# Tokens of all four tiles in PSUM, three banks and a new order for the second pass of a hybrid conv, retention and expert block

### What does this kernel compute?

```python
def peer(xn, w_q, sub_keys, u_tab, v_tab):        # xn: 512 kept tokens x 1024, blocks of 256
        q = (xb @ w_q).reshape(PEER_BLOCK, 8, 2, 128)
        s = jnp.einsum("thpd,hpkd->thpk", q, sub_keys)
        s_top, i_top = lax.top_k(s, 16)
        ...
        c_top, c_idx = lax.top_k(cand.reshape(PEER_BLOCK, 8, 256), 16)
        expert = ia * 128 + ib
        gate = jax.nn.softmax(c_top, axis=-1)
        u = jnp.take(u_tab, expert, axis=0)        # 16 rows of 1024 floats per token and head
        act = jax.nn.gelu(jnp.einsum("thkd,td->thk", u, xb))
        return jnp.einsum("thk,thkd->td", gate * act, jnp.take(v_tab, expert, axis=0))

# ahead of it, for the residual stream h (16 meta tokens and 512 tokens):
z = rmsnorm(h) @ w_in            # a, b, q, k, v, g, gate_c, gate_r
merged = sigmoid(gate_c) * conv_module(a, b, ...) + sigmoid(gate_r) * retention(q, k, v, g, ...)
h = h + merged @ w_out
h = h + peer(rmsnorm(h), w_q, sub_keys, peer_u, peer_v)
y = rmsnorm(h)
```

### What does the change do?

The queries and scores of heads 0 and 1 for tile 1 are computed right behind those of tile 0, ahead of heads 2 and 3, and all six steps stand before the loop over groups instead of four. The normed tokens of tiles 0 and 1 are copied to the PSUM tile token_rows too (banks 5 and 6), as those of tiles 2 and 3 were, and every dot reads them there. Units of the second pass rotate over banks 2, 3 and 4 instead of 2 to 6. Their order is changed and pauses are added. VectorE's norm of tile 1 stands after the second dot, its history copy after the last dot of group 0, and it does 24 taps in a group instead of 20. The last group's rows are added by column half instead of by row, but for the last four.

```diff
--- before.py
+++ after.py
@@ -63,8 +63,8 @@
 
 
 FIRST, REST = range(NA), range(NA, NT)
-HEAD_STEPS = [(0, 0), (1, 0), (2, NA), (3, NA), (0, 1), (1, 1)] + [(h, NA) for h in range(4, PH)]
-FRONT_STEPS = 4
+HEAD_STEPS = [(0, 0), (1, 0), (0, 1), (1, 1), (2, NA), (3, NA)] + [(h, NA) for h in range(4, PH)]
+FRONT_STEPS = 6
 
 
 def first_units():
@@ -139,20 +139,20 @@
         return [("dve", "scale_o", h, i) for i in REST]
 
     units += inner(0) + inner(1) + [("v2", 1, 2, "act", 7)] + outer(0) + [("v2", 1, 3, "act", 7)] + scaled(0) + outer(1)
-    units += inner(2) + [("g", 1, 2, "dve", 7)] + scaled(1) + inner(3) + [("g", 1, 3, "dve", 7)] + outer(2) + outer(3)
-    units += [("gr", 0, 2, "act", 7)] + scaled(2) + scaled(3) + [("gr", 0, 3, "act", 7)]
+    units += inner(2) + scaled(1) + [("g", 1, 2, "dve", 7)] + inner(3) + [("g", 1, 3, "dve", 7)] + outer(2)
+    units += [("gr", 0, 2, "act", 7)] + scaled(2) + outer(3) + [("gr", 0, 3, "act", 7)] + scaled(3)
     units += [("oT", t, 0, "act", 0.35) for t in REST] + [("gr", 1, 2, "act", 7)] + [("oT", t, 1, "act", 0.35) for t in REST]
     units += [("gr", 1, 3, "act", 7)] + [("gc", n, t, "act", 7) for n in range(2) for t in REST]
-    units += [("mean2", 0, 0, "dve", 2), ("act", "square_c", 0, 0)]
-    units += [("rp", 0, t, "dve", 7) for t in REST]
-    units += [("var2", 0, 0, "act", 2), ("dve", "scale_c", 0, 0), ("act", "gate_c", 0, 0), ("dve", "gate_c", 0, 0)]
-    units += [("rp", 1, t, "dve", 7) for t in REST]
+    units += [("mean2", 0, 0, "dve", 2), ("rp", 0, 2, "dve", 7), ("rp", 0, 3, "dve", 7), ("act", "square_c", 0, 0)]
+    units += [("rp", 1, 2, "dve", 7), ("var2", 0, 0, "act", 2), ("dve", "scale_c", 0, 0), ("rp", 1, 3, "dve", 7), ("pause", 6)]
+    units += [("act", "gate_c", 0, 0), ("dve", "gate_c", 0, 0), ("pause", 8)]
     units += [("cp", n, t, "dve", 4) for t in REST for n in range(2)]
     units += [("pause", 8)] + [("mT", 2, i, "act", 0.35) for i in range(2)] + [("wo", 0, 2, "dve", 7)]
-    units += [("mT", 3, i, "act", 0.35) for i in range(2)] + [("wo", 0, 3, "dve", 7), ("wo", 1, 2, "dve", 7)]
-    units += [("act", "rms", 2, 0), ("dve", "norm", 2, 0), ("wo", 1, 3, "dve", 7), ("act", "rms", 3, 0), ("dve", "norm", 3, 0)]
-    units += [("pause", 6)] + [("zT", 2, i, "act", 0.35) for i in range(2)]
-    units += [("pause", 7)] + [("zT", 3, i, "act", 0.35) for i in range(2)]
+    units += [("mT", 3, i, "act", 0.35) for i in range(2)] + [("wo", 0, 3, "dve", 7)] + [("wo", 1, t, "dve", 7) for t in REST]
+    for t, after in ((2, 7), (3, 5)):
+        units += [("pause", 5), ("act", "rms", t, 0), ("dve", "norm", t, 0), ("pause", after - 5)]
+    for t in REST:
+        units += [("pause", 7)] + [("zT", t, i, "act", 0.35) for i in range(2)]
     for hp in range(2 * PH + 1):
         if hp < 2 * PH:
             units += [("wq", hp, 0, "act", 3.7)]
@@ -198,13 +198,14 @@
 
 
     plan, holder, count, turn = {}, {}, {"act": 0, "dve": 0, "scaled": 0}, 0
+    tokens_normed = first_units().index(("zT", 0, 0, "act"))
     conv_ends = first_units().index(("var", 0, 0, "act"))
     rest = [step[2:6] for step in background() if step[1] == "unit"]
     for n, (stage, i, j, owner) in enumerate(first_units() + rest):
         beside = n >= len(first_units())
         if beside and n == len(first_units()):
             turn = 0
-        bank = 2 + turn % (3 if stage in ("wq", "s") else BANKS - 3) if beside else turn % (FRONT_BANKS if n <= conv_ends else BANKS - 1 if stage in ("zT", "wqA", "sA") else BANKS)
+        bank = 2 + turn % 3 if beside else turn % (FRONT_BANKS if n <= conv_ends or n >= tokens_normed else BANKS)
         turn += 1
         count[owner] += 1
         plan[stage, i, j] = (n, bank, holder.get(bank), (owner, count[owner]))
@@ -946,6 +947,7 @@
 
                 group = GROUPS - 1
                 pe.wait_ge(lhs_ready, group * 4 + (i + 1))
+                group_rows = []
                 for c in range(4):
                     k = 4 * i + c
                     if k < SLOTS:
@@ -954,8 +956,14 @@
                     else:
                         pe.wait_ge(u_in[k - SLOTS], (GROUPS * TOP // SLOTS + 1) * 16)
                         rows = u_ring[:, k - SLOTS, :]
+                    if i == LAST_ORDER[-1]:
+                        for n in range(2):
+                            nc.tensor.matmul(y[n][32 * c:32 * c + 32, :], lhs_w[:, k, :], rows[:, n * N:(n + 1) * N], start=False, stop=False)
+                    group_rows.append((c, k, rows))
+                if i != LAST_ORDER[-1]:
                     for n in range(2):
-                        nc.tensor.matmul(y[n][32 * c:32 * c + 32, :], lhs_w[:, k, :], rows[:, n * N:(n + 1) * N], start=False, stop=False)
+                        for c, k, rows in group_rows:
+                            nc.tensor.matmul(y[n][32 * c:32 * c + 32, :], lhs_w[:, k, :], rows[:, n * N:(n + 1) * N], start=False, stop=False)
 
             def close_sum():
                 for n in range(2):
@@ -1245,22 +1253,37 @@
                 wait_emptied(act, "sA", h, t)
                 act.sem_inc(scores_ready, 1)
 
+            def place_rows(t):
+
+                act.wait_ge(xn2_ready, t + 1)
+                if t == 0:
+                    for before in plan["before the rows"]:
+                        wait_emptied(act, *before)
+                else:
+
+                    act.wait_ge(u_used, SLOTS + t * PH * TOP)
+                A(token_rows, xn2[:, t, :], ACT.Copy).then_inc(rows_placed, 1)
+
             for n in range(2):
                 keep_queries(n)
                 keep_scores(n)
+            place_rows(0)
             softmax(0)
             act_step_beside("act", "rms", 1, 0)
             for i in range(2):
                 act_step_beside("unit", "zT", 1, i)
+            def tanh(group):
+                act.wait_ge(arg_ready, group + 1)
+                A(small["th"], small["arg"], ACT.Tanh, scale=float(np.sqrt(2 / np.pi))).then_inc(tanh_ready, 1)
+
             for n in range(2, FRONT_STEPS):
+                if n == FRONT_STEPS - 1:
+                    softmax(1)
+                    tanh(0)
                 keep_queries(n)
                 if n > 2:
                     keep_scores(n - 1)
             keep_scores(FRONT_STEPS - 1)
-
-            def tanh(group):
-                act.wait_ge(arg_ready, group + 1)
-                A(small["th"], small["arg"], ACT.Tanh, scale=float(np.sqrt(2 / np.pi))).then_inc(tanh_ready, 1)
 
             def keep_weights(group):
 
@@ -1302,36 +1325,22 @@
                 act.wait_ge(fin_step, NT + 1)
                 A(stat[:, 59:60], stat[:, at + 1:at + 2], ACT.Sqrt, bias=stat[:, 58:59]).then_inc(fin_ssq, 1)
 
-            def place_rows(t):
-
-                act.wait_ge(xn2_ready, t + 1)
-                if t == NA:
-                    for before in plan["before the rows"]:
-                        wait_emptied(act, *before)
-                else:
-
-                    act.wait_ge(u_used, SLOTS + t * PH * TOP)
-                A(token_rows, xn2[:, t, :], ACT.Copy).then_inc(rows_placed, 1)
-
             def act_beside(place):
                 for at, kind, stage, i, j, owner in steps_beside:
                     if at == place and (kind == "act" or owner == "act" or stage in ("q2", "k2", "g")):
                         act_step_beside(kind, stage, i, j)
 
             for h in range(GROUPS + 1):
-                if h == NA * PH - 1:
-                    place_rows(NA)
-                if h % PH == 0 and NA < h // PH < NT:
+                if h % PH == 0 and 0 < h // PH < NT:
                     place_rows(h // PH)
                 if h > 0:
                     keep_weights(h - 1)
                     for k in range(TOP):
                         place_weight(k)
                 for group in routed_in(h):
-                    softmax(group)
+                    if h > 0:
+                        softmax(group)
                 act_beside(h * QUARTERS)
-                if h == 0:
-                    tanh(h)
                 act_beside(h * QUARTERS + 1)
                 if 0 < h < GROUPS:
                     tanh(h)
@@ -1665,24 +1674,23 @@
             dve.wait_ge(iota_set, 1)
             for _ in route(0):
                 pass
-            for n in range(2):
-                dve_step_beside("unit", "wo", n, 1)
+            dve_step_beside("unit", "wo", 0, 1)
             second_route = route(1)
             some(second_route, 8)
-            dve_step_beside("dve", "norm", 1, 0)
-            dve.wait_ge(conv_done, CT)
-            link(nc.vector.tensor_copy(h_a[:, :, 0:TAPS - 1], h_a[:, :, TA:TA + TAPS - 1]))
-            dve.sem_inc(h_moved, 1)
+            dve_step_beside("unit", "wo", 1, 1)
+
+            def move_history():
+
+                dve.wait_ge(conv_done, CT)
+                link(nc.vector.tensor_copy(h_a[:, :, 0:TAPS - 1], h_a[:, :, TA:TA + TAPS - 1]))
+                dve.sem_inc(h_moved, 1)
 
             def dot(group, k):
 
                 t = group // PH
```

(16 more changed lines are left out.)

### What does the profiler show before the change?

The page is one execution under the profiler, slowest core; times in us unless marked ns, Lnnn a source line. Parts: engine busy times, 40 slices in busy tenths (PEclk is TensorE's granted clock), DMA queues, the critical chain, the costliest instruction groups (busy, mean ns, idle before and its releaser), DMA issues.

```text
span 1800.4 us, 16393 instructions
## 1 busy us (share of the span) xinstructions
PE 1116.4 (62%) x4884; PEld 574.3 (32%) x4884; DVE 1223.1 (68%) x2941; ACT 357.6 (20%) x998; POOL 1159.0 (64%) x1053
## 2 busy tenths in 40 slices
PE   6998997778686668686664454555433333343335
PEld 6975745655442223232222222222100001000001
DVE  3764116856898997767766676777777777777552
ACT  5443302220111322031112111211100112001001
POOL 5672302576776777766757777677777777777774
PEclk9998998898898888798787767766656666666556
DMA  7441615999999999999989999999999999999998
GB/s 282 147 181 47 256 54 172 346 399 411 413 400 412 388 390 360 412 346 386 409 336 406 409 409 397 409 410 410 409 405 407 401 404 408 404 406 403 400 409 312
DMA packets 159449, 637.56 MB, mean 354 GB/s; under 512 B 18288, under 2 KB 19184, under 8 KB 153472
## 3 DMA queue, kind: packets, MB, share of 16 engines
q0 software_dynamic: 147456, 536.94, 75.8%
q1 hardware_dynamic: 11904, 99.57, 14.0%
HBM read 634.34 MB, written 2.10 MB: 353 GB/s over the span
## 4 chain that ended last, share of the span: by engine, by line
DMA 27%; PE 24%; POOL 22%; DVE 13%; issue 10%; ACT 2%; SPq 1%; DVEq 0%; POOLq 0%; ACTq 0%
DMA arena<-in_peer_v,arena 13%; DMA arena<-in_peer_u,arena 13%; POOL arena L1799 11%; POOL arena L1789 11%; PE bank L610 8%; PE bank L940 6%; DVE arena L1685 6%; PE bank L669 6%; PE token_rows L610 3%; DVE arena L1416 1%; PE bank L958 1%; DVE token_rows L1416 1%; DMA w_whole<-in_w_halves 1%; ACT arena L1274 1%; PE bank L619 0%
## 5 line engine op out<-in xcount | busy, mean ns | idle before, releaser
L940 PE MATMUL bank<-arena 128*32 128x512 f32 x1984 | 388.0, 923 | 610.0 <-DMA arena<-in_peer_v,arena 559.5
L1789 POOL DMA_INDIRECT arena<-in_peer_u,arena x512 | 525.6, 1027 | 259.9 <-issue 134.5
L1799 POOL DMA_INDIRECT arena<-in_peer_v,arena x496 | 507.8, 1024 | 270.2 <-PE bank L940 136.5
L1685 DVE CUSTOM_DVE_ANT_0 arena<-arena,token_rows 128x1024 bf16<-128x1024 f32 x256 | 312.5, 1221 | 169.8 <-DMA arena<-in_peer_u,arena 164.8
L1685 DVE CUSTOM_DVE_ANT_0 arena<-arena 128x1024 bf16<-128x1024 f32 x256 | 313.7, 1225 | 140.2 <-DMA arena<-in_peer_u,arena 133.9
L610 PE MATMUL bank<-arena 128*128 128x256 f32 (+3 forms) x1146 | 343.7, 454 | 5.6 <-DVE arena L1472 3.4
L940 PEld LDWEIGHTS bank<-arena 128*32 128x32 f32 x1984 | 76.0, 144 | 811.7 <-issue 742.6
L610 PEld LDWEIGHTS bank<-arena 128*128 128x128 f32 (+1 forms) x1146 | 212.2, 200 | 156.7 <-issue 135.7
L1771 POOL TENSOR_TENSOR w_low<-w_whole,w_high 128x2048 fp32r<-128x2048 f32 x24 | 110.3, 4601 | 88.4 <-ACT w_high L1034 88.4
L610 PE MATMUL token_rows<-arena 128*128 128x512 f32 (+1 forms) x398 | 148.9, 531 | 27.4 <-DVE arena L1536 17.8
L1263 ACT ACTIVATE arena<-arena 128x16 f32<-128x16 f32 x32 | 6.9, 216 | 594.1 <-DVEq L1702 594.1
(11 more groups left out here) (193 smaller groups left out, 1108.5 us busy)
## 6 DMA issues: line engine op xcount, KB each, us to landing
arena<-in_w_in SPq DMA_DIRECT2D x12, 2048.0 KB, 10.4
w_whole<-in_w_in SPq DMA_DIRECT2D x8, 2048.0 KB, 7.5
arena<-in_peer_wq SPq DMA_DIRECT2D x8, 2048.0 KB, 10.4
arena<-in_ret_proj SPq DMA_DIRECT2D x4, 2048.0 KB, 10.9
arena<-in_w_out SPq DMA_DIRECT2D x4, 2048.0 KB, 13.7
arena<-in_peer_u,arena POOLq DMA_INDIRECT x512, 9.1
arena<-in_peer_v,arena POOLq DMA_INDIRECT x512, 9.0
w_whole<-in_w_halves SPq DMA_DIRECT2D x3, 2048.0 KB, 12.6
```

The lines of the kernel that those rows point to most:

```text
L940: last = nc.tensor.matmul(y[n][32 * c:32 * c + 32, :], lhs_w[:, k, :], v_ring[:, k % SLOTS, n * N:(n + 1) * N], start=False, stop=False)
L1685: nc.vector.tensor_tensor_reduce(out=junk, in0=u_ring[:, k % SLOTS, :], in1=rows, scale=1.0, scalar=0.0, op0=ALU.mult, op1=ALU.add, accum_ ...
L1789: nc.gpsimd.indirect_dma_start(u_ring[:, k % SLOTS, :], None, peer_u, bass.IndirectOffsetOnAxis(experts[:, at:at + 1], 0)).then_inc(u_in[k ...
L1799: nc.gpsimd.indirect_dma_start(v_ring[:, k % SLOTS, :], None, peer_v, bass.IndirectOffsetOnAxis(turned_e[:, at:at + 1], 0)).then_inc(v_in[ ...
```

### How fast was the old version?

| | |
|---|---|
| median of 3 runs | 1800.49 us |
| profiled execution, its own time | 1802.22 us |
| its span | 1800.4 us |
| PE, DVE, ACT, POOL busy | 62%, 68%, 20%, 64% |
| DMA, mean over the span | 354 GB/s, 637.56 MB |
| gathers (software queue) | 536.94 MB |
| mean granted TensorE clock | 0.782 |

### What did the forecast say?

The gathers were taken to bound the kernel from about 340 us on, so only stretches with unfed DMA engines could give time back: 1800 - 8 + 3 + 3 - 1 - 2, so 1795 us, range 1777 to 1812 us.

### What happened to the run time?

Run time stayed within half a per cent, up by 0.32%.

The changed kernel takes 1808.01 us (median of 20 runs, 1803.77 to 1817.44), the kernel before 1804.41 us beside it. The ratio is 1.0032 with a 95% interval of 1.002 to 1.0045: slower by about 6 us by that ratio, by 3.6 us between the two medians, where 5 us faster was forecast. 1808 us lies in the range of 1777 to 1812 us, and "within 1%" was the likeliest case, but the sign was wrong.

What follows compares the result with a forecast made beforehand.

Steps and rivals of the forecast that it cites:

- within 1%: Whole kernel: the case that its time stays within 1% of the kernel before; chance 0.70.
- The new pauses give back 8 us: Second pass: rms and channel gates a visit behind what they read close most gaps at 920 and 820 us; minus 8 us.
- that at 760 us: Dip at 760 to 780 us (286 GB/s), after the close of a tile: expected to stay.
- The dots gain nothing, the PSUM tokens are worth under 2 us: VectorE's dots: 1,225 ns with both operands in SBUF, 1,221 ns with tokens in PSUM; worth under 2 us.
- Three banks, the row copy and the denser taps cost 3 us: Three banks instead of five, a row copy at group 8, 24 taps a group instead of 20: about 3 us more.
- the strongest way to a slower kernel: Groups 5 to 12: PE waits in order for VectorE's scaling steps with three banks, v gathers starve; 1815 us.
- The front is plus 3, net: Before the loop: earlier weight load minus 9 us, later first add_rows some 20 us on PE, much hidden; net plus 3.
- The changed last rows give 1: End of the kernel: the changed adding of the last group's rows saves 1 us.

### Why the prediction missed the sign

The forecast was 5 us faster; the kernel became 0.32% (about 6 us) slower. The main cause is the new order of the second pass with its pauses and its denser taps. Order and pauses were to give back 8 us and the taps to cost a part of 3; together they cost 0.47%, about 8 us. That was measured with the tokens in SBUF and five banks on both sides: with the new front, the old order and 20 taps the ratio to the kernel before was 0.9981 (0.9959 to 1.0003), with the new order, the pauses and 24 taps 1.0028 (1.0009 to 1.0047). The two largest effects, three banks and the tokens in PSUM, are two sides of one trade, as the copy takes two of the five banks; together they moved the ratio only from 1.0028 to 1.0032. Four parts make up the result, each from two runs that differ in it:

| part | ratios | effect |
|---|---|---|
| new front (and the last group's rows) | 1 to 0.9981 | -0.19%, not told from nought |
| new order, pauses, 24 taps | 0.9981 to 1.0028 | +0.47%, 8 us |
| five banks to three | 1.0028 to 1.0105 | +0.77%, 14 us |
| tokens of tiles 0 and 1 in PSUM | 1.0105 to 1.0032 | -0.73%, -13 us |

The last two sizes are rough. They share the run at 1.0105, which was executed four times (interval 1.007 to 1.0141); by the medians they are 8 and -10 us. The parts were measured in this sequence only, so another sequence might share them out otherwise. That 1808 us fell into the range of 1777 to 1812 us was luck: the last two parts were each forecast some 11 us too small (by the ratios), in opposite directions, and cancelled.

- **"The new pauses give back 8 us": the step that failed for the sign.** The gap at 920 us closed (263 to 412 GB/s), that at 820 us too (360 to 406), and that at 760 us, which was expected to stay, as well (286 to 406). What failed is counting only gaps that close. With order, pauses and taps alone moved, the stretches from 700 to 800 and from 900 to 1000 us rose from 383 and 369 to 411 and 403 GB/s, but those from 600 to 700 and from 800 to 900 us fell as much, from 381 and 404 to 349 and 375 GB/s, and those from 500 to 600 and from 1000 to 1100 us fell from 411 and 407 to 396 and 394. One of the gaps is cp standing a single place behind the gate that it needs (7.4 us of TensorE's wait). How much of the plus 8 us is the taps is open: with the old order and 24 taps the ratio was 1.0 (0.9984 to 1.0016). Against that run the new order and the pauses still cost 0.28%, some 5 us, with intervals that touch, and gave nothing back.
- **"The dots gain nothing, the PSUM tokens are worth under 2 us": wrong, a term of some 13 us.** The dot takes 1221 ns from PSUM and 1225 ns from SBUF, and that was read rightly, but the price was looked for on VectorE. It falls on GpSimd. With both operands in SBUF a dot holds up an issue that begins inside it: with three banks and the tokens in SBUF a v gather's issue takes 1168 ns between 400 and 900 us, with the tokens in PSUM 948 ns. With the last two tiles' dots moved to SBUF and nothing else, the kernel before took 1846.26 us instead of 1804.22. What the copy itself costs, one wait of 9.0 us of a dot for it among others, is inside the 13 us. The trace of the kernel before held the clue: GpSimd's mean of 1.03 us mixes 1.12 to 1.15 us between 400 and 900 us, where the dots read SBUF, with 0.94 to 0.95 us between 1100 and 1600 us, where they read PSUM. The Trainium skill, SBUF — State Buffer, Who interferes with whom, has the rule: a VectorE instruction with two SBUF inputs contends with a GpSimd instruction that reads SBUF. By that rule the trace agrees in one direction, an issue that starts in a dot is longer (by 0.70 us with 0.81 us of the dot left, by 0.59 us with 0.72 us left); a dot that starts in an issue kept its 1.23 us.
- **"Three banks, the row copy and the denser taps cost 3 us": the mechanism was right, the size was not.** It was also named as the strongest way to a slower kernel, at 1815 us. The three banks alone cost about 14 us. TensorE works in order, so a unit that waits for VectorE to empty its bank holds back add_rows, and with them the v gathers: one wait of 15.85 us from 580 us on and one of 7.99 us from 605 us on took the rate from 382 and 389 to 286 and 272 GB/s, in all (96 + 117) x 20 / 410 = 10 us; with five banks the two stretches kept 390 and 395 GB/s. GpSimd's waits for add_rows rose from 136.5 us in the kernel before to 222.9 us, but most of that is no sign of the banks: with the tokens in SBUF they are 139.8 us with five banks and 166.3 us with three, and the last 56.6 us are time that the shorter issues leave over.
- **"The front is plus 3, net": a few us too high.** The wait for the weights of heads 4 and 5 went, the first add_rows came 8.4 us later, and from 280 to 400 us the rates of the six stretches of 20 us sum to 1850 GB/s before and 1848 after. Together with the changed last rows it measured 0.9981 (0.9959 to 1.0003), -3 us with an interval that ends at nought: the forecast of plus 3 and minus 1 was somewhat too high.
- **"The changed last rows give 1": not isolated.**

### What carries over to other kernels?

A new order has to be priced by the gaps it opens, unit by unit against the visit that empties or feeds it, not only by those it closes. When GpSimd issues gathers beside VectorE, compare its issue time in stretches with different operands of VectorE, not VectorE's own time: a dot that gains 4 ns can be worth some 13 us elsewhere. What is paid for it counts as much: banks taken from work that an in-order engine does between two urgent tasks turn each late visit of another engine into a wait of the urgent work, and here the price ate the whole gain.

### What did the runs show of the hardware?

- A VectorE instruction with both input tensors in SBUF lengthens a gather's issue on GpSimd that begins while it runs: beside a dot from 0.94 to as much as 1.97 us (kernel before, 702 us), beside a TENSOR_TENSOR of 128x512 to 1.45 us (changed kernel, 484 us). It leaves an issue that has begun alone (0.94 us). With the tokens in PSUM the mean issue is 0.95 us, dots or not.
- The gathers' DMA hides this while its own 1.28 us per row is the longer; with 1.38 us per issue and gap, measured between 1400 and 1500 us, GpSimd becomes the bound, and the rate falls from 403 to 375 GB/s.
- In tiles 0 and 1 the path of the gain is not shown. From 400 to 500 us the kernel before issued only 63 rows and the rate was 410 GB/s all the same: by an estimate 63 x 0.52 MB = 33 MB of the 41 MB moved, the rest other loads. A longer issue should then cost nothing while the rings are full; that it costs after each stall, when GpSimd has to refill them, is inferred.
